# The second block's attention in two groups of 256 queries, one before the expert picks and one between them

### What does this kernel compute?

```python
def attend(qn, qr, kn, kr, v):
    s = jnp.einsum('bqhd,bkhd->bhqk', qn, kn) + jnp.einsum('bqhd,bkd->bhqk', qr, kr)
    p = jax.nn.softmax(s.astype(jnp.float32) * ATTN_SCALE, axis=-1).astype(v.dtype)
    return jnp.einsum('bhqk,bkhd->bqhd', p, v)

def merge_branches(u, attn_heads, ...):
    y_a = attn_heads.reshape(b, n, N_HEADS * V_DIM) @ w_o_mla
    ...
    return (g[..., :D_MODEL] * y_a + g[..., D_MODEL:] * y_c) @ w_out

def peer_ffn(h, w_pq, sub_keys, u_tab, v_tab):       # for 128 tokens at a time
        q = (xc @ w_pq).reshape(P_CHUNK, P_HEADS, 2, P_DK // 2)
        s = jnp.einsum('thpd,hpkd->thpk', q, sub_keys)
        s_top, i_top = lax.top_k(s, P_TOPK)
        ...
        act = jax.nn.gelu(jnp.einsum('thkd,td->thk', u_tab[expert], xc), approximate=False)
        return jnp.einsum('thk,thkd->td', gate * act, v_tab[expert])
```

### What does the change do?

Attention becomes a generator that is run for one group of 256 queries (tiles 0 and 1) ahead of the first dense work, and for the other group (tiles 2 and 3) in steps between the picks, ahead of the dense work of those tiles. Keys and values are made anew in each group, the values by pairs of heads. The swapped part of the queries comes from more columns of the weights in place of a product with a permutation. Uses of PSUM in the attention, the routes and the sums of the picks are bound to given pairs of banks. Four tiles of the later group (rows of x, gates, the convolution branch, modulation rows; 1 MB each) are parked in HBM and brought back behind the second attention, and the query and key/value weights are loaded twice. The first 352 picks use six slots. The route of batch 5 begins later, and batch 4 does two route steps behind each pair of picks.

```diff
+NARROW = 352
 class Psum:
+    def bank(self, n, among):
+        if among:
+            at = self.own.get(among, 0)
+            at += at % n
+            self.own[among] = at + n
+            return 2 * among[at // 2 % len(among)] + at % 2
...
     def steps(self, b):
-        return 2 if self.picks(b) < 4 * TOPK else 1
+        return 2 if self.picks(b) < 4 * TOPK or b == 4 else 1
...
-        return 3 if self.finishes(b) else 0
+        return 13 if b == 4 else 3 if self.finishes(b) else 0
...
-    def attention():
-        unit_q, wq = weights(2, 1536)
+    def attention(g):
+        my, items = k.work[g], k.heads_order[g]
+        for_scores, for_turned, for_rest = (((0, 1), (2,), (3,)), ((2,), (3,), (1,)))[g]
+        unit_q, wq = weights(2, 2048)
         unit_kv, wkv = weights(1, 2048)
...
+        def value_rows(p):
+            u = take(("v", g, p), n=2, among=for_rest)
+            for j in range(KT):
+                last = pe.matmul(u.pair[:, j // 3, (j % 3) * P:(j % 3 + 1) * P], my.ckv[:, j * P:(j + 1) * P], wkv[:, 0, D + p * P:D + (p + 1) * P],
+                                 start=True, stop=True)
...
+        queries(0, range(4))
+        yield
         keys(0)
+        yield
+        yield from k.gap(2)
+        for c in range(len(items) + 4):
+            if g and 0 <= c - 3 < len(items):
+                transposes(c - 3)
+            if c < len(items):
+                h, i = items[c]
                 scores(c)
+                if c % 4 == 1 and h + 2 < AH:
+                    keys(h // 2 + 1)
+                if c % 4 == 2 and h // 4 + 1 < AH // 4:
+                    queries(h // 4 + 1, (0, 1) if c % 8 == 2 else (2, 3))
+            if g == 0 and 0 <= c - 3 < len(items):
                 transposes(c - 3)
+            if c >= 4 and c % 4 == 0:
+                value_rows(c // 4 - 1)
             if c >= 4 and c % 4 == 3:
+                u = values((c - 4) // 4)
+            yield
...
-            if u_ == 2:
-                yield from k.pause(g)
...
     def peer():
-        late = dense(1)
+        late = chained(attention(1), dense(1))
...
-                acc = take(("peer", i), n=2)
+                acc = take(("peer", i), n=2, among=(i % 2,))
...
-    attention()
+    for _ in attention(0):
+        pass
...
+    for g in range(2):
+        weights("w_uq", 0)
+        weights("w_ukv", 0, 2048)
...
+        if g:
+            sp.wait_ge(*k.psum.of["q", 1, AH // 4 - 1, 3].free)
+            sp.wait_ge(*k.psum.of["a_v", 1, AH // 2 - 1].full[-1])
+            back("merged", s.hold_merged, s.back_merged)
+            back("sig", s.hold_sig, s.back_sig)
+            back("x", s.hold_x, s.back_x)
+            back("rows", s.hold_rows, s.back_rows)
...
-            slot = pick % 6 if pick < 2 * PH * TOPK else (pick - 2 * PH * TOPK) % 10
+            slot = pick % 6 if pick < NARROW else (pick - NARROW) % 10
```

More of the change, by code:

```diff
@@ L289, in memory, with several @@
[L289 to L293, removed]
+    k.mstat = at("mstat", 53184, [P, 4, 4])
+    cq1, rope2_1 = at("cq1", 4368, [P, 2, PAIR]), at("rope2_1", 21800, [P, 2, PAIR])
+    ckv1 = at("ckv1", 32808, [P, NKV])
+    def several(name, words, shape):
+        return [at(f"{name}{i}", word, shape)[:] for i, word in enumerate(words)]
@@ new lines, in memory @@
+    k.work = [Work(k.cq[:, :, 0:PAIR], k.ckv, k.rope2[:, :, 0:PAIR], several("Q0_", [38952 + PAIR * i for i in range(8)], [P, PAIR]),
+                   several("turn0_", [33576, 33832], [P, PAIR]), several("V0_", [48168, 48936], [P, KT, P]),
+                   several("probs0_", [49704 + NKV * i for i in range(4)], [P, NKV]), several("probsT0_", [34600], [P, KT, 2 * PAIR])),
+              Work(cq1[:], ckv1[:], rope2_1[:], several("Q1_", [40232 + PAIR * i for i in range(7)] + [32552], [P, PAIR]),
+                   several("turn1_", [19752, 20008], [P, PAIR]), several("V1_", [18216], [P, KT, P]),
+                   several("probs1_", [38696, 39464, 18984], [P, NKV]), several("probsT1_", [29480], [P, KT, 2 * PAIR]))]
@@ L694, in conv_out, with queries @@
                 feature_norm("n_ckv_c", CTX, 3, 1)
-    def attention():
-        unit_q, wq = weights(2, 1536)
+    def attention(g):
+        my, items = k.work[g], k.heads_order[g]
+        for_scores, for_turned, for_rest = (((0, 1), (2,), (3,)), ((2,), (3,), (1,)))[g]
+        unit_q, wq = weights(2, 2048)
         unit_kv, wkv = weights(1, 2048)
-        k.lent = k.ring.turn(load=False)
         pe.wait_ge(s.feature, 3)
[L701 to L713, removed]
+        if g == 0:
+            k.lent = k.ring.turn(load=False)
+            my.probsT.append(k.weight(k.lent)[:, 0:KT * 2 * PAIR].rearrange("p (j t) -> p j t", j=KT))
+        else:
+            pe.wait_ge(s.ckv_moved, 1)
+        def queries(q, parts):
+            places = (2 * q * P, (2 * q + 1) * P, AH * NOPE + q * P, AH * QK + q * P)
+            for v in parts:
+                u, k0 = take(("q", g, q, v), among=for_rest), places[v]
+                chain(u.pair[:, 0, 0:PAIR], [(wq[:, c, k0:k0 + P], my.cq[:, c, :]) for c in range(2)]).then_inc(u.fill())
+            if q == AH // 4 - 1 and v == 3:
@@ L747, in transposes, with values @@
             last.then_inc(u.fill())
[L749 to L756, removed]
+        def values(p):
+            V, PT = my.V[p % len(my.V)], my.probsT[p % len(my.probsT)]
+            u = take(("a_v", g, p), among=for_rest)
+            pe.wait_ge(*ps.of["v", g, p].free)
+            for c in range(4 * p, 4 * p + 4):
+                pe.wait_ge(*ps.of["a_t", g, c].free)
             for j in range(KT):
                 for a in range(2):
-                    rows = slice(a * VD, (a + 1) * VD)
-                    last = pe.matmul(u.pair[rows, 0, 0:2 * P], k.values[j][:, (2 * p + a) * VD:(2 * p + a + 1) * VD], k.probsT[q][:, j, a * 2 * P:(a + 1) * 2 * P],
+                    last = pe.matmul(u.pair[a * VD:(a + 1) * VD, 0, 0:PAIR], V[:, j, a * VD:(a + 1) * VD], PT[:, j, a * PAIR:(a + 1) * PAIR],
                                      start=j == 0, stop=j == KT - 1)
@@ L763, in values @@
             return u
-        k.probs.append(k.weight(k.lent)[:, UNIT - D:UNIT - D + NKV])
-        k.probsT.append(k.weight(k.lent)[:, 0:KT * SEQ].rearrange("p (j t) -> p j t", t=SEQ))
-        queries(0)
+        queries(0, range(4))
+        yield
         keys(0)
[L769 to L772, removed]
+        yield
[4 more added lines that the diff above has]
+            if c < len(items):
+                h, i = items[c]
                 scores(c)
-                if i == 1 and h % 4 == 3 and h + 1 < AH:
-                    queries(h // 4 + 1)
-                if i == 1 and h % 2 == 1 and h + 1 < AH:
+                if c % 4 == 1 and h + 2 < AH:
                     keys(h // 2 + 1)
-            if 0 <= c - 3 < AH * NT:
+                if c % 4 == 2 and h // 4 + 1 < AH // 4:
+                    queries(h // 4 + 1, (0, 1) if c % 8 == 2 else (2, 3))
+            if g == 0 and 0 <= c - 3 < len(items):
                 transposes(c - 3)
+            if c >= 4 and c % 4 == 0:
+                value_rows(c // 4 - 1)
             if c >= 4 and c % 4 == 3:
-                u = values((c - 4) // 8, (c - 4) // 4 % 2)
-        k.ring_done[k.lent] = u.full[-1]
+                u = values((c - 4) // 4)
+            yield
+        if g == 0:
+            k.ring_done[k.lent] = u.full[-1]
+        yield from k.gap(2)
     def merge(g, tiles_):
@@ L1159, in conv_out, with attention, queries @@
         feature_norm("n_ckv_c", [k.ckv[:, SEQ:NKV]], CTX, 128, 3, k.feature_root[2])
[L1161 to L1171, removed]
+    def attention(g):
+        my, items = k.work[g], k.heads_order[g]
+        if g == 0:
+            hold("merged", of["pw", KC - 1].free, s.hold_merged)
+        else:
+            act.wait_ge(s.hold_rows, 16)
+            act.wait_ge(s.hold_sig, 16)
+            act.wait_ge(s.merged, KC)
+            act.wait_ge(s.h2, 2)
+        def queries(q):
@@ L1172, in queries @@
             for x in range(2):
-                u = of["q", g, x]
+                u = of["q", g, q, x]
                 act.wait_ge(*u.full[-1])
[L1175 to L1178, removed]
-            copy_out(("q_rope", g), k.turn[0], of["q_rope", g].pair[:, 0, :])
+                for a in range(2):
+                    ins = act.activation(my.Q[(4 * q + 2 * x + a) % 8][0:NOPE, :], u.pair[a * NOPE:(a + 1) * NOPE, 0, 0:PAIR], ACT.Copy)
@@ L1181, in keys, with value_rows @@
+                ins.then_inc(u.out)
         def keys(p):
-            K, u = k.K[p % 2], of["k", p]
+            K, u = k.K[p % 2], of["k", g, p]
             act.wait_ge(*u.full[-1])
+            if g == 0 and p == 1:
+                act.wait_ge(s.hold_merged, 16)
             act.activation(halves(K[0:NOPE, 0, :]), u.pair[0:NOPE, :, 0:KH], ACT.Copy)
             act.activation(halves(K[0:NOPE, 1, :]), u.pair[NOPE:P, :, 0:KH], ACT.Copy).then_inc(u.out)
+        def value_rows(p):
+            n = len(my.V)
```

(129 more changed lines are left out.)

156 lines of the change are left out of this document (80 added, 76 removed).

### Where does the old version spend its time?

How to read it: one execution, slowest core, us unless ns; L and a number is a source line. 1 busy time by engine, 2 the same in 40 slices (tenths; PEclk the granted TensorE clock), 3 DMA queues, 4 the chain that set the end, 5 groups by cost and what they waited for, 6 DMA issues and landing times.

```text
span 3002.5 us, 23370 instructions
## 1 busy us (share of the span) xinstructions
PE 2639.8 (88%) x8074; PEld 1387.7 (46%) x8074; DVE 1573.3 (52%) x3510; ACT 651.6 (22%) x1573; POOL 547.8 (18%) x523
## 2 busy tenths in 40 slices
PE   8998999999998999999999988889877777777776
PEld 3684446666444444356657533445432323232222
DVE  1106335443106991266634676647675676758554
ACT  2114220001001002156511112212121221222111
POOL 0000000000000000000001343334434434434332
PEclk9997899999999999999999998999999899999999
DMA  3220023343221221000236999999999999999997
GB/s 137 99 84 1 22 84 140 140 168 128 90 77 64 84 79 49 14 1 1 81 117 253 380 377 384 398 392 411 411 419 404 387 420 420 420 420 420 420 420 313
DMA packets 87156, 685.25 MB, mean 228 GB/s; under 512 B 9960, under 2 KB 10600, under 8 KB 12800
## 3 DMA queue, kind: packets, MB, share of 16 engines
q0 software_dynamic: 73728, 536.90, 44.0%
q1 hardware_dynamic: 11264, 141.82, 12.4%
q10 hardware_dynamic: 2048, 5.03, 0.5%
HBM read 681.62 MB, written 2.10 MB: 228 GB/s over the span
## 4 chain that ended last, share of the span: by engine, by line
PE 64%; DMA 23%; DVE 8%; ACT 3%; issue 1%; POOL 0%; ACTq 0%; DVEq 0%
PE psum L345 34%; DMA weights<-in_experts,expert 12%; PE psum L896 12%; DMA slot<-in_experts,expert 11%; PE psum L829 3%; PE psum L738 3%; PE psum L683 2%; PE psum L796 2%; DVE slot L1835 2%; PE psum L760 1%; DVE weights L1835 1%; PE psum L811 1%; PE psum L746 1%; ACT spare_row L1292 1%; PE psum L519 1%
## 5 line engine op out<-in xcount | busy, mean ns | idle before, releaser
L896 PE MATMUL psum<-slot,spare_row 128*128 128x512 f32 x1096 | 518.6, 618 | 123.0 <-ACT spare_row L1292 120.6
L896 PE MATMUL psum<-weights,spare_row 128*128 128x512 f32 x952 | 457.2, 625 | 152.4 <-ACT spare_row L1292 145.8
L1835 DVE CUSTOM_DVE_ANT_0 slot<-slot,hT 128x1024 f32<-128x1024 f32 x274 | 333.6, 1222 | 198.2 <-DMA slot<-in_experts,expert 196.6
L345 PE MATMUL psum<-xnT,weights 128*128 128x257 f32 (+2 forms) x1568 | 423.8, 432 | 2.8 <-DVE xnT L1341 2.8
L896 PEld LDWEIGHTS psum<-slot,spare_row 128*128 128x128 f32 x1096 | 207.0, 196 | 410.9 <-issue 211.9
L1889 POOL DMA_INDIRECT weights<-in_experts,expert x238 | 253.2, 1064 | 767.6 <-PE psum L896 399.2
L1835 DVE CUSTOM_DVE_ANT_0 weights<-weights,hT 128x1024 f32<-128x1024 f32 x238 | 290.0, 1223 | 182.8 <-DMA weights<-in_experts,expert 181.8
L896 PEld LDWEIGHTS psum<-weights,spare_row 128*128 128x128 f32 x952 | 180.1, 198 | 416.9 <-ACT spare_row L1292 215.1
L1889 POOL DMA_INDIRECT slot<-in_experts,expert x274 | 291.4, 1064 | 418.6 <-PE psum L896 404.0
L345 PEld LDWEIGHTS psum<-xnT,weights 128*128 128x128 f32 x1568 | 298.8, 191 | 118.5 <-issue 82.2
L1287 ACT ACTIVATE coef<-hidden 128x2 f32<-128x2 f32 (+1 forms) x257 | 52.2, 203 | 1004.5 <-DVE hidden L1835 1004.5
(11 more groups left out here) (320 smaller groups left out, 2534.0 us busy)
## 6 DMA issues: line engine op xcount, KB each, us to landing
weights<-in_w_mod SPq DMA_DIRECT2D x12, 2048.0 KB, 8.7
weights<-in_w_up SPq DMA_DIRECT2D x11, 2048.0 KB, 7.7
weights<-in_w_in SPq DMA_DIRECT2D x8, 2048.0 KB, 8.7
weights<-in_w_pq SPq DMA_DIRECT2D x8, 2048.0 KB, 10.4
weights<-in_w_out SPq DMA_DIRECT2D x6, 2048.0 KB, 8.7
weights<-in_w_in_t SPq DMA_DIRECT2D x4, 2048.0 KB, 10.7
weights<-in_w_down SPq DMA_DIRECT2D x4, 2048.0 KB, 7.8
weights<-in_w_o_mla SPq DMA_DIRECT2D x4, 2048.0 KB, 8.7
```

The source lines that it names most:

```text
L345: last = pe.matmul(out, lhsT, rhs, start=start and n == 0, stop=stop and n == len(pairs) - 1)
L896: last = pe.matmul(acc.pair[:, half, :], k.diags[pick % 8], k.slots[slot][:, D + half * 512:D + (half + 1) * 512], start=h0 == 0 and j == ...
L1835: ins = dve.tensor_tensor_reduce(slot[:, 0:D], slot[:, 0:D], k.h2[:, i, :], 1.0, 0.0, ALU.mult, ALU.add, hid[:, j:j + 1])
```

### What were the times without the change?

| | before |
|---|---|
| time, median of 3 runs | 3001.97 us (2996.91 to 3003.27) |
| profiled execution, its own time | 3003.84 us |
| its span | 3002.5 us |
| TensorE busy (PE) | 2639.8 us, 88% |
| VectorE busy (DVE) | 1573.3 us, 52% |
| ScalarE busy (ACT) | 651.6 us, 22% |
| GpSimd (POOL), which issues the gathers | 547.8 us, 18% |
| DMA traffic | 685.25 MB, mean 228 GB/s |
| chain that ended last | PE 64%, DMA 23%, DVE 8%, ACT 3% |

### Faster or slower?

The kernel now needs 1.3% more time.

The changed kernel takes 3039.73 us (median of 4 executions, 3034.17 to 3043.09) where the kernel before takes 3002.59 us beside it: 1.0126 times as long, 95% interval 1.0106 to 1.0146, or 37 us more. The profiled execution has a span of 3039.5 us.

A forecast was written before the change was run, and what follows sets the result against it. The prediction took TensorE to bound the serial attention and the gathers to bound the picks once the dense work is over. Its terms, -98 + 90 + 5 - 12 = -15 us, gave 2987 us, range 2940 to 3030 us.

The forecast's parts named there:

- The gathers begin about 98 us earlier: Serial attention: 32 items fewer at 3.31 us each, 106 us, less some 8 us for remade keys and narrower value pieces.
- A pair of picks with an item costs TensorE 7.2 us: Picks with second attention: 3.64 us for the pair plus 3.6 us for one item with its keys and values.
- a step is 7.5 us, so 36 steps give back 90 us: Second attention between picks: 7.5 us with softmax waiting against the gathers' 5.0 us, 2.5 us over some 36 steps.
- The rival that the prediction named: Attention between picks: engines wait in order, 8.5 us a step, 126 us back, near 3023 us; slower overall had chance 0.35.
- The reloads cost 5 us: Weights and parked tiles brought back: about 7 MB at 0.42 MB a us, mostly hidden, adding 5 us.
- the dense work runs 12 us faster: Dense work of tiles 2 and 3 beside picks: TensorE rests less, clock nearer 1.00, saving 12 us.

### Why was the prediction wrong?

The forecast was 2987 us, 15 us faster, in a range of 2940 to 3030; it is 37 us slower, outside the range and on the other side.

The main cause of the measured outcome: the steps of the second attention between the picks do not run at TensorE's pace but at that of a ring of waits between engines that each go through their work in fixed order, ScalarE and VectorE above all. ScalarE takes Exp and GELU in turn, with a table load of 1.28 us ahead of each; VectorE's maximum stands behind its piece of the route; TensorE's transposes stand behind a ScalarE copy that stands behind Exp. One pair of picks with its step takes about 8.6 us (65 gathers in 279 us). With the ring shortened at three links (Identity in place of Exp, so that no table is switched; the copy ahead of Exp; VectorE's maximum and scaling over an eighth of their columns) and all of TensorE's work kept, the kernel took 3007.63 us, 32 of the 37 us less, and the first 42 pairs of picks, which hold this attention, took 293.9 us in place of 337.5. With over a third of TensorE's matmuls taken out of these steps and nothing else, it took 3044.38 us, no less. Those edits shorten the ring as a whole; how much of the rest the six slots hold is open.

- *The gathers begin about 98 us earlier, since 32 of 64 attention items leave the serial stage.* Held: 95.9 us, from the first GELU of the picks at 1631.6 to 1535.7 us. That start moves by 9 us between executions of kernels that are alike up to it, so the closeness is in part luck.
- *A pair of picks with an item costs TensorE 7.2 us.* Held as TensorE's own work: with the ring shortened the pair took 7.2 us, TensorE busy for 96% of it.
- *With some waiting on the softmax a step is 7.5 us, so 36 steps give back 90 us.* This step failed. The attention cost 127.5 us over the gathers' pace, or 8.5 us a step, 37 us more than forecast, which alone turns -15 into +22. The waiting was put at 0.3 us; the price of Exp and GELU in turn, and of waits that each engine meets in its own fixed order, was left out. The rival that the prediction named, engines that wait for each other in order at 8.5 us a step and 3023 us in all, had the step right, and missed mostly by the next term.
- *The reloads cost 5 us, and the dense work runs 12 us faster on a TensorE that rests less.* This term failed too, and by 12 us: everything outside the first 42 pairs nets +5.3 us in place of -7. The dense work found no better pace: 16 to 19 picks in 50 us at 363 to 416 GB/s, the DMA engines nearly full (a share of 0.95 to 1.01) as they were before (0.95 and 1.00), and a granted clock of 0.95, between the 0.93 and 0.97 of its two stretches before. The reloads were put at about 7 MB, mostly hidden; the kernel moved 12.4 MB more (697.62 against 685.25), and the four parked tiles came back from 1868 us on, where the DMA has no room: 4.2 MB at 0.42 MB a us make 10 us, an estimate.

What each link is worth: without table switches the kernel took 3026.56 us, with the copy first 3028.36 us, with lighter VectorE work 3039.30 us, that is 13, 11 and 0 us less than the change, give or take some 8 to 10 us each; the three together gave 32 us. No single link holds the loss. Whether the links hide one another is not shown: over the 42 pairs of the profiled executions the single edits took off 16.0, 18.4 and 7.9 us, 42.3 in sum, and the three together 43.6. For TensorE's work the medians show it: lightened alone it gave nothing, and without table switches, 3026.56 to 3009.67 us, it gave 17 us.

With the ring shortened by these three edits the change only breaks even: TensorE's 7.2 us against the 5.0 us of a pair of gathers costs some 84 of the 96 us gained (293.9 us for 42 pairs against 210).

The Trainium skill, "Perfetto Trace Analysis", section "Optimization Strategy", says that interleaving regimes with different most-contended engines may improve performance. The trace here does not bear it out: attention alone had TensorE busy for 48.17 of 50 us and picks alone had the DMA full (1.01), yet with the two interleaved neither was full (39.55 to 45.70 of 50 us and 0.62 to 0.76 in three stretches), as they shared ScalarE and VectorE in one fixed order.

The Trainium skill, "ScalarE: Activation LUTs", section "Table sets: the hidden batching unit", advises doing all calls of one table set before those of the next. The runs agree in direction: in the first 43 pairs the table of the GELU was loaded 33 times, with Identity in place of Exp 3 times, and 13 us were gone (16 us over the 42 pairs).

### What carries over to other kernels?

Work moved from a serial stage into the gaps of another stage has to fit on every engine that it uses, in the order in which the programs stand: add up one turn around all waits of the merged loop, not just the busy time of the fullest engine. If the two kinds of work use functions of different tables on ScalarE, each turn pays for two loads. If lightening the busiest engine's work changes nothing, look for a ring of waits, and shorten several of its links together: no single one need hold the loss.

### What did the runs show of the hardware?

Where the load of a table stands is not the same for the two functions. Ahead of Exp it ran behind the wait for VectorE (the wait ended by the maximum, then 1.28 us at 1707.67, then Exp at 1708.96), so all of it lay on the ring; ahead of the first GELU of the picks it ran at 1532.7 us, before the GELU itself at 1535.7. A switch cost 1283 ns and no more: Exp began 0.01 us behind the load's end, and a load ahead of the GELU began at 1711.37 us, 0.01 us behind the end of the copy before it. The Trainium skill, "ScalarE: Activation LUTs", section "What ACT_TABLE_LOAD costs", has the same 1283 ns and a drain of about 1380 ns with it; the trace shows no such drain here.

Less work on TensorE made its remaining work slower: with over a third of its matmuls taken out of the attention steps the granted clock over that stage was 0.85 in place of 0.95 (a mixture of the 1.2 and 2.4 GHz levels), and one kind of matmul that the edit left alone, a pick's 128x512 product, took 730 ns on average in place of 616 in one set of its slots and 629 in place of 600 in the other; with the ring shortened, TensorE busy 96% of the time, it was 0.99.
